# A seven-product feed-forward: its four weight sums on VectorE, and its first product copied from one PSUM bank into another

## The edit

GpSimd's loop over the units goes. VectorE makes t1 and t3 in one subtraction of 128x1024 values into a tile with two buffers, and t2 and t4 in one of 128x512 each. ScalarE's copy of the first product goes into the PSUM bank in which TensorE then accumulates the fifth product, so VectorE's add for c11 goes, and the silu and the product for c11 read that bank. VectorE's sum for c22 stands ahead of its split of the next unit's second row of weights, no longer behind it. The hidden rows of the units are made in the tile of their low part. The store of x no longer waits for the scale and shift of x, which ScalarE now makes after the reload. The order of the first unit's preparation on ScalarE and VectorE is changed. Conversions of the down matrix cover the 1408 columns that are used, not 2048.

```diff
-        TW12 = at("t1_t2", T0 + 8, [P, 2, 4, P])
-        TW34 = at("t3_t4", 44, [P, 2, 4, P])
+        T13 = at("t1_t3", T0 + 4, [P, 2, 2, 4, P])
+        T2F = at("t2", 44, [P, 4, P])
+        T4F = at("t4", 46, [P, 4, P])
...
+        hid_rows = lambda i: HLF[:, 2 * i:2 * i + 2] if i < 10 else HF2[:]
...
+        columns_used = lambda ph, i, j: CH if ph not in ("down1", "down2") or (isinstance(i, int) and i == 3 and j >= 2) else 11 * P
...
+        unit_out = lambda u: hid_rows(u // 2 + 1) if u % 2 else SIL[:]
...
-            pool.wait_ge(s["y_ready"], 16)
+            pool.wait_ge(s["ut_ready"], 24)
+            pool.wait_ge(s["uh_ready"], 24)
             pool.dma_start(x_dram, X[:]).then_inc(s["x_store"], 16)
...
-            for u in range(UNITS):
-                raw = unit_raw(u)
-                pool.wait_ge(*unit_load(u))
-                if u:
-                    pool.wait_ge(*lo_made("t1", u - 1))
-                    pool.wait_ge(*raw_made(2, u - 1))
-                else:
-                    pool.wait_ge(s["xn_ready"], 24)
-                nc.gpsimd.tensor_tensor(TW12[:, 0], raw[:, 0:4, P:2 * P], raw[:, 0:4, 0:P], ALU.subtract).then_inc(s["t_raw"], 1)
-                pool.wait_ge(*raw_made(1, u))
-                if u:
-                    pool.wait_ge(*lo_made("t2", u - 1))
-                    pool.wait_ge(*raw_made(4, u - 1))
-                nc.gpsimd.tensor_tensor(TW12[:, 1], raw[:, 4:8, P:2 * P], TW12[:, 0], ALU.subtract).then_inc(s["t_raw"], 1)
-                if u:
-                    pool.wait_ge(*lo_made("t3", u - 1))
-                else:
-                    pool.wait_ge(s["mm"], CB["ffn2"] + 2)
-                nc.gpsimd.tensor_tensor(TW34[:, 0], raw[:, 4:8, P:2 * P], raw[:, 0:4, P:2 * P], ALU.subtract).then_inc(s["t_raw"], 1)
-                pool.wait_ge(*raw_made(2, u))
-                if u:
-                    pool.wait_ge(*lo_made("t4", u - 1))
-                nc.gpsimd.tensor_tensor(TW34[:, 1], raw[:, 4:8, 0:P], TW12[:, 1], ALU.subtract).then_inc(s["t_raw"], 1)
...
             def copy_p1(u):
                 act.wait_ge(*product_done(u, 1))
-                if u % 2:
-                    act.wait_ge(s["hid_lo"], 11 + u // 2 + 1)
-                elif u:
-                    act.wait_ge(*sum_made("hid_c11", u - 1))
+                if u < 2:
+                    act.wait_ge(free[u], UB2)
                 else:
-                    act.wait_ge(s["free1"], UB2)
-                A((SIL, HF)[u % 2][:, 0, 0:HALF], PS[:, BANK_A[u % 2], 0:HALF], ACT.Copy).then_inc(s["half_out"], 1)
+                    act.wait_ge(*(sum_made("hid_c11", u - 2) if u % 2 else out_made("silu_c11", u - 2)))
+                A(PS[:, BANK_B[u % 2], 0:HALF], PS[:, BANK_A[u % 2], 0:HALF], ACT.Copy).then_inc(s["half_out"], 1)
...
             def silu_c11(u):
-                act.wait_ge(*sum_made("c11", u))
-                A(SIL[:, 0, 0:HALF], SIL[:, 0, 0:HALF], ACT.Silu).then_inc(s["half_out"], 1)
+                act.wait_ge(*product_done(u, 5))
+                if u:
+                    act.wait_ge(*sum_made("hid_c11", u - 1))
+                else:
+                    act.wait_ge(s["free1"], UB2)
+                A(SIL[:, 0, 0:HALF], PS[:, BANK_B[0], 0:HALF], ACT.Silu).then_inc(s["half_out"], 1)
...
                 hi_b11(0)
                 hi_t1(0)
-                hi_t2(0)
                 act.wait_ge(s["x_store"], 16)
                 sum_hi(1, S2H[:])
                 sum_hi(2, S3H[:])
+                hi_t2(0)
+                act.wait_ge(s["mm"], CB["ffn2"] + 2)
+                sum_hi(3, UH[:, 0:4, HALF:L])
                 hi_b2(0)
+                hi_t3(0)
                 act.wait_ge(s["kv_store"], 64)
+                hidden_hi(0)
                 for u in range(UNITS):
                     v = u + 1
                     copy_p1(u)
-                    if u == 0:
-                        sum_hi(3, UH[:, 0:4, HALF:L])
                     if v < UNITS:
                         hi_b11(v)
                     copy_p5(u)
-                    if u == 0:
-                        hi_t3(0)
-                        hidden_hi(0)
                     if v < UNITS:
                         hi_t1(v)
                     hi_t4(u)
...
-                    split_only(ph, 4, 3)
+                    hi_step(ph, 0, 4, 0)
+                    act.wait_ge(s["x_reload"], 16)
+                    for f in range(KT):
+                        residual_in(4, f)
...
-            def add_c11(u):
-                dve.wait_ge(*product_done(u, 5))
-                dve.wait_ge(*out_made("p1", u))
-                c = (SIL, HF)[u % 2][:, 0, 0:HALF]
-                V.tensor_tensor(c, c, PS[:, BANK_B[u % 2], 0:HALF], ALU.add).then_inc(s["half_sum"], 1)
 
             def add_c22(u):
                 dve.wait_ge(*product_done(u, 6))
                 dve.wait_ge(*out_made("p5", u))
-                c = (SIL, HF)[u % 2][:, 1, HALF:L]
+                c = unit_out(u)[:, 1, HALF:L]
                 V.tensor_tensor(c, c, PS[:, BANK_A[u % 2], 0:HALF], ALU.add).then_inc(s["half_sum"], 1)
 
             def hidden_c11(u):
-                dve.wait_ge(*sum_made("c11", u))
+                dve.wait_ge(*product_done(u, 5))
                 dve.wait_ge(*out_made("silu_c11", u - 1))
-                V.tensor_tensor(HF[:, 0, 0:HALF], HF[:, 0, 0:HALF], SIL[:, 0, 0:HALF], ALU.mult).then_inc(s["half_sum"], 1)
+                V.tensor_tensor(unit_out(u)[:, 0, 0:HALF], SIL[:, 0, 0:HALF], PS[:, BANK_B[1], 0:HALF], ALU.mult).then_inc(s["half_sum"], 1)
...
+            def make_t13(u):
+                dve.wait_ge(*unit_load(u))
+                if u >= 2:
+                    dve.wait_ge(*lo_made("t3", u - 2))
+                    dve.wait_ge(*raw_made("t2", u - 2))
+                raw = unit_raw(u)
+                V.tensor_tensor(T13[:, u % 2], raw[:, :, P:2 * P].rearrange("p (h k) n -> p h k n", h=2),
+                                raw[:, 0:4].rearrange("p k (h n) -> p h k n", h=2), ALU.subtract).then_inc(s["t_raw"], 1)
+
+            def make_t2(u):
+                dve.wait_ge(*raw_made("t13", u))
+                if u:
+                    dve.wait_ge(*raw_made("t4", u - 1))
+                    dve.wait_ge(*lo_made("t2", u - 1))
+                else:
+                    dve.wait_ge(s["mm"], CB["ffn2"] + 2)
+                V.tensor_tensor(T2F[:], unit_raw(u)[:, 4:8, P:2 * P], T13[:, u % 2, 0], ALU.subtract).then_inc(s["t_raw"], 1)
+
+            def make_t4(u):
+                dve.wait_ge(*raw_made("t2", u))
+                if u:
+                    dve.wait_ge(*lo_made("t4", u - 1))
+                V.tensor_tensor(T4F[:], unit_raw(u)[:, 4:8, 0:P], T2F[:], ALU.subtract).then_inc(s["t_raw"], 1)
...
+                dve.wait_ge(s["xn_ready"], 24)
+                make_t13(0)
                 dve.wait_ge(s["ut_ready"], 24)
                 V.tensor_tensor(SF[:, 0], UF[:, 0:4, HALF:L], UF[:, 4:8, HALF:L], ALU.add).then_inc(s["half_sum"], 1)
+                V.tensor_tensor(SF[:, 2], UF[:, 0:4, 0:HALF], UF[:, 0:4, HALF:L], ALU.subtract).then_inc(s["half_sum"], 1)
                 dve.wait_ge(s["half_sum"], 1)
                 V.tensor_tensor(SF[:, 1], SF[:, 0], UF[:, 0:4, 0:HALF], ALU.subtract).then_inc(s["half_sum"], 1)
-                V.tensor_tensor(SF[:, 2], UF[:, 0:4, 0:HALF], UF[:, 0:4, HALF:L], ALU.subtract).then_inc(s["half_sum"], 1)
-                dve.wait_ge(s["half_sum"], 2)
+                dve.wait_ge(s["half_sum"], 3)
                 V.tensor_tensor(SF[:, 3], UF[:, 4:8, 0:HALF], SF[:, 1], ALU.subtract).then_inc(s["half_sum"], 1)
                 sum_lo(0, S1L[:], S1H[:])
                 lo_b11(0)
                 lo_t1(0)
-                lo_t2(0)
                 sum_lo(1, S2L[:], S2H[:])
+                sum_lo(2, S3L[:], S3H[:])
+                make_t2(0)
                 dve.wait_ge(s["mm"], CB["ffn2"] + 2)
                 dve.wait_ge(s["free0"], UB2)
-                V.tensor_tensor(HF[:], SIL[:], PS[:, 2:4], ALU.mult).then_inc(s["free1"], 1)
+                V.tensor_tensor(hid_rows(0), SIL[:], PS[:, 2:4], ALU.mult).then_inc(s["free1"], 1)
+                lo_t2(0)
+                sum_lo(3, UL[:, 0:4, HALF:L], UH[:, 0:4, HALF:L])
                 lo_b2(0)
-                sum_lo(3, UL[:, 0:4, HALF:L], UH[:, 0:4, HALF:L])
-                sum_lo(2, S3L[:], S3H[:])
+                make_t4(0)
                 lo_t3(0)
                 dve.wait_ge(s["free1"], UB2)
                 hidden_lo(0)
                 for u in range(UNITS):
                     v = u + 1
                     if v < UNITS:
+                        make_t13(v)
                         lo_b11(v)
+                        make_t2(v)
                         lo_t1(v)
                     lo_t4(u)
                     if u and u % 2 == 0:
                         hidden_c21(u - 1)
                     if v < UNITS:
                         lo_t2(v)
+                        make_t4(v)
                     else:
```

(98 more changed lines are left out.)

12 lines of the change are left out of this document (6 added, 6 removed).

## What the kernel has to compute

```python
def swiglu(u, w_gate, w_up, w_down):
    return (jax.nn.silu(u @ w_gate) * (u @ w_up)) @ w_down
...
    u = modulate(x, sh3, sc3)
    y = swiglu(u, ffn2_w_gate, ffn2_w_up, ffn2_w_down)
    x = layer_norm(DEEPNORM_ALPHA * x + FFN_RES_WEIGHT * (1 + g3[:, None, :]) * y, ln3_g, ln3_b)
```

## Baseline

| | before |
|---|---|
| median of three runs | 1848.18 us |
| the profiled execution's own time | 1847.85 us |
| its span in the trace | 1846.1 us |
| TensorE busy | 1789.2 us, 97% |
| VectorE busy | 1220.4 us, 66% |
| ScalarE busy | 826.0 us, 45% |
| GpSimd busy | 550.5 us, 30% |
| first of the units' matmuls starts, last one starts (us from the span's start) | 887.6, 1104.5 |
| granted TensorE clock from 880 us to 1106 us | 1.00 (of 2.4 GHz) |

### Its profile

One profiled execution on the slowest core, in us unless ns is written; L12 is line 12 of the kernel. 1 busy time (PEld: TensorE's weight loads), 2 busy tenths in 40 slices (PEclk: granted clock), 3 DMA queues, 4 the chain that ended last, 5 costly groups with the idle time before them and its releaser, 6 DMA issues.

```text
span 1846.1 us, 24446 instructions
## 1 busy us (share of the span) xinstructions
PE 1789.2 (97%) x9432; PEld 1493.3 (81%) x9432; DVE 1220.4 (66%) x1359; ACT 826.0 (45%) x1000; POOL 550.5 (30%) x551
## 2 busy tenths in 40 slices
PE   4999999999999999999899999999999999999998
PEld 3888888877888687887899998887888877888877
DVE  6556657566889997547888873368772467456452
ACT  3222223247566865326655552256232546234351
POOL 0411111041899641002655630041203921301000
PEclk8999999999999999999999999999999999999999
DMA  8466656464333233443323334365813332552411
GB/s 326 160 189 196 184 169 205 149 207 140 100 104 124 101 128 137 137 146 116 115 92 113 95 101 132 94 199 197 185 47 128 121 97 94 137 173 91 148 46 46
DMA packets 202616, 252.27 MB, mean 137 GB/s; under 512 B 6075, under 2 KB 180955, under 8 KB 200219
## 3 DMA queue, kind: packets, MB, share of 16 engines
q1 hardware_dynamic: 183595, 171.27, 29.0%
q0 software_dynamic: 13904, 55.62, 10.4%
q10 hardware_dynamic: 5024, 24.12, 3.5%
HBM read 229.49 MB, written 21.50 MB: 136 GB/s over the span
## 4 chain that ended last, share of the span: by engine, by line
PE 71%; POOL 8%; issue 8%; DVE 7%; ACT 3%; DMA 2%; SPq 1%; DVEq 0%; POOLq 0%; ACTq 0%
PE ps L2562 23%; PE ps L2761 12%; PE ps L2628 11%; POOL conv_out L548 6%; PE ps L2777 4%; PE ps L2592 3%; PE ps L3013 2%; PE ps L2959 2%; PE ps L3174 2%; PE ps L3092 2%; POOL squares_sum L529 2%; DVE w_lo L1448 1%; DMA w_raw<-in_ffn_w_gate 1%; PE ps L3024 1%; DVE b_lo L1625 1%
## 5 line engine op out<-in xcount | busy, mean ns | idle before, releaser
L1448 DVE TENSOR_TENSOR w_lo<-w_raw,w_hi 128x2048 fp32r<-128x2048 f32 x136 | 317.1, 2332 | 324.0 <-ACT w_hi L695 321.7
L695 ACT ACTIVATE w_hi<-w_raw 128x2048 fp32r<-128x2048 f32 x134 | 256.3, 1913 | 531.6 <-PE ps L2562 189.2
L2562 PE MATMUL ps<-u_hi,w_hi 128*128 128x512 f32 x656 | 257.9, 393 | 0.2 <-DVE w_lo L1448 0.2
L2562 PE MATMUL ps<-u_hi,w_lo 128*128 128x512 f32 x656 | 255.3, 389 | 0.0
L2562 PE MATMUL ps<-u_lo,w_hi 128*128 128x512 f32 x656 | 255.3, 389 | 0.0
L548 POOL TENSOR_TENSOR conv_out<-conv_out,conv_tap 128x512 f32<-128x512 f32 x106 | 168.8, 1592 | 65.2 <-ACT conv_tap L1002 50.5
L2562 PEld LDWEIGHTS ps<-u_hi,w_hi 128*128 128x128 f32 x656 | 123.2, 188 | 27.4 <-issue 1.3
L2562 PEld LDWEIGHTS ps<-u_lo,w_hi 128*128 128x128 f32 x656 | 123.2, 188 | 26.2 <-issue 1.0
L2562 PEld LDWEIGHTS ps<-u_hi,w_lo 128*128 128x128 f32 x656 | 123.2, 188 | 25.7
L2628 PE MATMUL ps<-hid_hi,w_hi 128*128 128x512 f32 x352 | 138.8, 394 | 0.7 <-DVE hid_lo L1597 0.7
L2628 PE MATMUL ps<-hid_hi,w_lo 128*128 128x512 f32 x352 | 137.1, 390 | 0.0
(11 more groups left out here) (600 smaller groups left out, 4279.8 us busy)
## 6 DMA issues: line engine op xcount, KB each, us to landing
w_raw<-in_w_in SPq DMA_DIRECT2D x44, 1024.0 KB, 5.2
ada_raw<-in_ada_w POOLq DMA_DIRECT2D x56, 512.0 KB, 4.9
w_raw<-in_ffn_w_gate SPq DMA_DIRECT2D x22, 1024.0 KB, 5.5
w_raw<-in_ffn_w_up SPq DMA_DIRECT2D x22, 1024.0 KB, 5.2
w_raw<-in_ffn_w_down SPq DMA_DIRECT2D x32, 704.0 KB, 4.6
ada_first<-in_ada_w SPq DMA_DIRECT2D x8, 1024.0 KB, 14.3
w_raw<-in_w_out SPq DMA_DIRECT2D x8, 1024.0 KB, 5.0
w_raw<-in_xa_wk SPq DMA_DIRECT2D x4, 1024.0 KB, 5.1
```

What stands on the lines that cost most here:

```text
L695: A(WHI[:, slot], WRAW[:, slot], ACT.Copy).then_inc(s["w_hi"], 1)
L1448: V.tensor_tensor(WLO[:, slot], WRAW[:, slot], WHI[:, slot].bitcast(F32), ALU.subtract).then_inc(s["w_lo"], 1)
L2562: ins = M(PS[:, 2 * j + t, 0:n], w[:, j, at_:at_ + P], a[:, k, 0:n], start=(k == 0 and q == 0), stop=(k == KT - 1 and q == 2))
```

## A guess before measuring

The prediction took TensorE to bound the units nearly everywhere, apart from its wait for VectorE's sum for c22. From 1848.2 us it took 8 us in the units and 2 us at the start: 1838 us, 1833.5 to 1843 us 8 times in 10.

## On the chip

Run time went down by 0.65%.

| | before | after |
|---|---|---|
| median | 1848.13 us (4 runs, 1847.71 to 1848.4) | 1836.35 us (4 runs, 1834.78 to 1837.34) |
| ratio | 1 | 0.9935, 95% interval 0.992 to 0.9951 |
| the profiled execution's own time; its span | 1847.85 us; 1846.1 us | 1834.78 us; 1833.1 us |
| VectorE busy | 1220.4 us | 1185.9 us |
| GpSimd busy | 550.5 us | 421.6 us |

A forecast was written before the change was run, and what follows sets the result against it.

The forecast's parts named there:

- GpSimd disturbs VectorE: Units: GpSimd's subtractions were read as slowing VectorE's splits, t2's taking 1446 ns where t4's equal one takes 679 ns.
- The rival that was named: Units: long splits not GpSimd's doing, VectorE needs over 12 us a unit, 1888 us; slower in all had 0.04.
- VectorE needs some 8.5 us a unit out of 10.1 us: Units: VectorE gains three instructions, about 2.7 us a unit, loses about as much, and nothing it makes is due at once.
- 8 us less in the units: Eight pairs of units, 905.17 us to 1074.65 us: TensorE's 0.8 us wait a pair goes, 169.5 us become about 161.5 us.
- 2 us at the start: First unit: x's store starts some 6 us earlier, but ScalarE's copy of the first product moves later; 2 us counted.
- The fear that the copy of the first product would come late: First unit: ScalarE's copy of the first product moves behind more work, so only 2 us were counted at the start.
- The down matrix should stay bound by TensorE: Down matrix: TensorE was to remain the bound there, with no change in time counted.
- Shorter conversions give nothing: Down matrix: the shortened conversions were to give no gain.

## Afterwards

### Why the prediction was right, and where it was not

Forecast were 1838 us (1833.5 to 1843 us); measured are 1836.35 us.

**The main cause.** Before, TensorE waited in each pair of units for VectorE's sum for c22. VectorE was late for two reasons together: GpSimd's four subtractions per unit stretched VectorE's instructions with two SBUF inputs, and the sum stood behind the longest of them, the split of the next second row of weights. The change removes both. From the units' ninth product to the down matrix the time fell from 199.6 us to 191.1 us, 8.5 us of the 11.8 us between the medians, and TensorE now runs 1608 matmuls in 193.20 us without a wait. The runs show that either cure is nearly enough. With the kernel before and only the sum moved ahead of the split, the kernel took 1840.85 us and that stretch 192.8 us, 6.8 us less; from the fourth pair of units on, a pair took 20.16 us, as in the changed kernel. With the changed kernel and the sum put back behind the split it took 1837.13 us, and the stretch 191.1 us.

**"GpSimd disturbs VectorE": right.** It was read from two equal splits of 1446 ns and 679 ns. With GpSimd silent the long one takes 691 ns and the split of the second row 1218 ns, not 1987 ns. With useless subtractions of GpSimd added to the changed kernel, the split of the first row goes from 684 ns to 1767 ns, and the kernel takes 1870.56 us. The rival that was named, VectorE setting the pace at some 2 us more a unit, did not come about, but that run shows its size: VectorE was busy for all of the 120 us from 920 us to 1040 us, and 15 units cost 34.2 us, some 2.3 us each.

**"VectorE needs some 8.5 us a unit out of 10.1 us": right.** It was busy 102.12 us of 120 us, 85%, which is 8.6 us of 10.1 us. The long splits lost 0.77 us and 0.755 us, as read.

**"8 us less in the units": right.** It was counted on eight pairs of units, 169.5 us that become about 161.5 us; the same matmuls now take 161.3 us, 8.2 us less (8.5 us with the last units). The 0.8 us that the prediction read from one pair would make only 6.4 us of it: seven pairs lost 0.87 us each, and the first, which took 22.3 us, lost 2.1 us.

**What the step missed: that the two cures replace each other.** The prediction counted them as one. Moving the sum leaves VectorE at 96% busy with GpSimd at work, which is just enough; silencing GpSimd, with one sum fewer on VectorE, leaves enough room that the order no longer matters. What the move of the first product into PSUM gives by itself (it removes that sum, 0.41 us per unit) was not tried alone.

**"2 us at the start": too little, 2.9 us.** The first eight products took 17.3 us before (887.9 to 905.2 us) and 14.4 us after. The store of x was thought to hold them. With the early store alone in the kernel before they took 16.1 us, so it accounts for 1.2 us. What the prediction did not count is the sum for c22 of the first unit, for which TensorE waited 1.3 us here as well: with only that sum moved ahead of the split in the kernel before, the eight products took 15.8 us, 1.5 us less. The two make 2.7 us of the 2.9 us, if they add; they were not run together without the rest. The fear that the copy of the first product would come late was right: it ends at 890.80 us, and the third product waits 2.3 us for it.

**"The down matrix should stay bound by TensorE": wrong by 1.6 us.** ScalarE's scaling of x moved behind the reload, but VectorE's wait for all eight scaled tiles was left ahead of its first split of the down matrix, where it had cost nothing. That split now starts at 1105.92 us, and TensorE waits 1.6 us. With VectorE's wait moved to the first sum that reads x TensorE runs on there without a stop, and the kernel took 1834.85 us, ratio 0.9928 (0.9912 to 0.9945) against 0.9935 (0.992 to 0.9951); the ranges overlap, and it is the trace that shows the 1.6 us.

**"Shorter conversions give nothing": wrong by about 2 us.** It holds while TensorE multiplies, but at the end of each down matrix ScalarE's conversions stand ahead of its squares for the layer norm. TensorE's waits for the sums of squares fell from 1.5 us to 0.6 us after the first down matrix, where the conversions are the only part of the change, and from 1.4 us to 0.2 us after the second. These 2.1 us and the lost 1.6 us nearly cancel, which is luck and part of why the sum came out so close.

### What to carry to other kernels

When two instructions of the same shape on VectorE have very different means, look at what GpSimd does at those times before counting the work: with GpSimd's share moved to it, VectorE makes 156 instructions in 120 us, not 126, and yet its busy time fell from 9.2 us a unit (105.11 us of 120 us, at 10.5 us a unit) to 8.6 us. Of these 0.6 us, the sum for c11 that went as well is 0.4 us. Before moving work between engines, price the order: a sum that another engine waits for belongs ahead of a split that nobody needs yet, and that one move, made alone, gave 6.9 us where the whole change gave 11.8 us. And when work moves later in a program, move the waits for it to the first reader as well, since an engine that keeps program order stops at the wait, not at the use.

### What the runs showed of the hardware

The interference is a whole wait for the other engine's instruction, by the engine whose instruction starts second. Two stretches of the kernel before show it, VectorE's and GpSimd's own timeline (start us, us, engine, line, instruction):

```profile
1046.92 1.74 DVE L1621 TENSOR_TENSOR t_lo<-t_t,t_hi 128x512 fp32r<-128x512 f32 x1
1048.58 0.41 DVE L1639 TENSOR_TENSOR silu_gate<-silu_gate,ps 128x256 f32<-128x256 f32 x1
1048.91 1.99 DVE L1672 TENSOR_TENSOR hid_lo<-hid_f,hid_hi 128x1024 fp32r<-128x1024 f32 x1
```

```profile
1046.81 1.29 POOL L585 TENSOR_TENSOR t_t<-w_raw,t_t 128x512 f32<-128x512 f32 x1 [1.29 <-DVE t_lo L1633]
1048.05 1.76 POOL L571 TENSOR_TENSOR t_t<-w_raw 128x512 f32<-128x512 f32 x1
```

GpSimd's subtraction ends at 1048.10 us (1046.81 + 1.29), and VectorE's split, which started 0.11 us behind it, ends 0.56 us later, at 1048.66 us: about what the split takes after another without a wait (0.60 us from start to start). GpSimd's next subtraction, which starts at 1048.05 us while that split still runs, takes 1.76 us and ends 1.15 us after the split. The sum with one input in PSUM between them takes its 0.41 us while GpSimd runs. The next split again ends 1.09 us after GpSimd's next subtraction (1048.05 + 1.76 = 1049.81 us), about its own length.

All instructions of the kernel before between 905 us and 1085 us keep to this. VectorE has 59 of 128x512 or 128x1024 with two SBUF inputs that start during a subtraction of GpSimd: each ends after it, by 0.55 to 0.56 us (512 values) or 1.08 to 1.09 us (1024 values). The 9 that run undisturbed until a subtraction starts during them keep their 0.68 to 0.69 us. The 36 subtractions that start during such an instruction end 1.14 to 1.17 us after it; the 33 others take 1.29 to 1.30 us.

The Trainium skill's page "SBUF — State Buffer", section "Who interferes with whom", says that a VectorE instruction with two SBUF inputs contends with a GpSimd instruction that reads SBUF, and that one with at most one SBUF input does not, outside the two-port modes. The trace agrees: 1.74 us against 0.69 us for the first kind, 0.41 us with and without GpSimd for the second.

A copy by ScalarE from one PSUM bank into another, 128x256 values, took 368 ns in the changed kernel (mean of 19), about what its copies from PSUM to SBUF take there (382 to 385 ns).
